# Reordering projection tiles, the first output tiles and the last residual parts in an 8-core transformer kernel

## The edit

Four edits. The string that orders the 26 projection tiles is another one: the same tiles, with the short latent ones at other places. `first_out` begins with tile 1 of the output projection, where it began with tile 0. The stage "dn" behind the attention counts as following a near stage, so its tiles 2 and 3 have `behind` 4 in place of 2. For the last two residual tiles of the three near "dn" stages with `st.last`, DVE makes `residual_lo` ahead of the weight splits of that tile.

```diff
@@ -163,7 +163,7 @@
         if st.near and kind in ("gu", "dn"):
-            follows = stages and stages[-1].near
+            follows = stages and (stages[-1].near or stages[-1].kind == "attention")
             for n, t in enumerate(tiles):
                 t.bank, t.behind = t.o // 2 % 2, 4 if n >= 4 or follows else 2
@@ -215,7 +215,7 @@
     tiles += [short[name[0]](int(name[1])) for name in
-              "K0 V0 Q0 v0 K1 r0 k0 V1 v1 Q1 r1 k1 K2 v2 q0 V2 k2 Q2 v3 q1 K3 k3 V3 Q3 q2 q3".split()]
+              "K0 V0 Q0 K1 r0 v0 V1 k0 Q1 K2 r1 v1 V2 k1 Q2 K3 q0 v2 Q3 k2 q1 V3 v3 q2 k3 q3".split()]
@@ -935,10 +935,10 @@
                     if m == len(items):
-                        first_out(0, (0, 1, 2, 4))
+                        first_out(1, (0, 1, 2, 4))
                     if m == len(items) + 2:
-                        first_out(0, (3, 5))
-                        first_out(1, (0, 1, 2, 3, 4, 5))
+                        first_out(1, (3, 5))
+                        first_out(0, (0, 1, 2, 3, 4, 5))
@@ -1598,6 +1598,10 @@
+                    if st.last and st.near and d >= KD - 2:
+                        residual_lo(st.norm, d, True)
+                        splits.upto(t.last_unit)
+                        continue
                     splits.upto(t.last_unit)
                     if st.last:
                         residual_lo(st.norm, d, st.near)
```

## The computation

```python
h = h + 0.5 * swiglu(rms_norm(h, ffn1_norm[l]), ffn1_w_gate[l], ffn1_w_up[l], ffn1_w_down[l])
hn = rms_norm(h, mix_norm[l])
# l == 0: ab_mixer;  l == 1: swa_mixer
h = h + mixer(hn)
h = h + 0.5 * swiglu(rms_norm(h, ffn2_norm[l]), ffn2_w_gate[l], ffn2_w_up[l], ffn2_w_down[l])
```

## Where the time went without the edit

| | |
|---|---|
| median of 3 runs | 1054.46 us (1054.04, 1054.46, 1070.63) |
| profiled execution | 1051.05 us, span of its slowest core (core 5) 1049.2 us |
| spans of the 8 cores | 1034.4 to 1049.2 us |
| granted clock | 0.993 to 0.995 on six cores, 0.981 and 0.979 on cores 4 and 5 |
| PE | 1012.9 us busy, 97% of the span |
| DVE | 605.1 us, 58% |
| ACT | 419.5 us, 40% |
| POOL | 150.4 us, 14% |

### One profiled run, no edit

How to read it: one execution, slowest core, us unless ns; L and a number is a source line. 1 busy time by engine, 2 the same in 40 slices (tenths; PEclk the granted TensorE clock), 3 DMA queues, 4 the chain that set the end, 5 groups by cost and what they waited for, 6 DMA issues and landing times.

```text
span 1049.2 us, 17876 instructions; the slowest of 8 cores (1034.4 to 1049.2 us)
## 1 busy us (share of the span) xinstructions
PE 1012.9 (97%) x7350; PEld 940.0 (90%) x7350; DVE 605.1 (58%) x914; ACT 419.5 (40%) x735; POOL 150.4 (14%) x159
## 2 busy tenths in 40 slices
PE   5999999999999999999899999999999999997998
PEld 5999999999999999999767799999999999974652
DVE  5544442344444556467565689778889779863000
ACT  5332321132222223133254466556566556643110
POOL 0000000000000222100001144224334224320000
PEclk9999999999999999999999999999999999998887
DMA  8523222323222222123201399977667768889980
GB/s 258 161 82 101 82 84 98 101 81 101 84 98 86 97 81 83 39 86 106 81 1 41 98 298 338 319 268 221 198 211 238 222 208 272 294 256 342 325 300 10
DMA packets 48833, 169.17 MB, mean 161 GB/s; under 512 B 5488, under 2 KB 7792, under 8 KB 48624
## 3 DMA queue, kind: packets, MB, share of 16 engines
q1 hardware_dynamic: 48608, 167.90, 49.8%
q10 hardware_dynamic: 144, 0.13, 0.0%
HBM read 167.75 MB, written 0.26 MB: 160 GB/s over the span
## 4 chain that ended last, share of the span: by engine, by line
PE 83%; issue 8%; DVE 6%; ACT 1%; DMA 1%; POOL 0%; SPq 0%; POOLq 0%; DVEq 0%; ACTq 0%
PE tile L680 43%; PE tile L688 21%; PE tile L690 10%; DVE w_lo L1455 2%; PE tile L970 2%; PE aux L911 2%; DMA h<-x_t 1%; DVE xg_near L1469 1%; PE tile L879 1%; PE aux L698 1%; PE aux L899 1%; PE aux L712 1%; DVE neg_max L1704 0%; DVE h L1589 0%; PE aux L824 0%
## 5 line engine op out<-in xcount | busy, mean ns | idle before, releaser
L680 PE MATMUL tile<-xg,w_hi 128*128 128x264 f32 x1760 | 289.6, 287 | 13.2 <-DVE xg L1469 12.4
L680 PEld LDWEIGHTS tile<-xg,w_hi 128*128 128x128 f32 x1760 | 245.4, 190 | 14.4 <-issue 13.6
L1159 ACT ACTIVATE w_hi<-raw 128x1024 fp32r<-128x1024 f32 (+1 forms) x131 | 129.2, 988 | 296.3 <-PE tile L680 286.3
L688 PE MATMUL tile<-xg_near,w_hi 128*128 128x416 f32 x720 | 217.3, 367 | 1.3 <-DVE xg_near L1469 1.3
L690 PE MATMUL tile<-xg_near,w_lo 128*128 128x208 f32 x720 | 186.0, 258 | 0.0
L680 PE MATMUL tile<-xg,w_lo 128*128 128x264 f32 x880 | 177.7, 284 | 0.0
L1455 DVE TENSOR_TENSOR w_lo<-raw,w_hi 128x1024 fp32r<-128x1024 f32 (+1 forms) x131 | 152.7, 1166 | 30.2 <-ACT w_hi L1159 28.2
L688 PEld LDWEIGHTS tile<-xg_near,w_hi 128*128 128x128 f32 x720 | 134.9, 187 | 2.8 <-DVE xg_near L1469 2.0
L690 PEld LDWEIGHTS tile<-xg_near,w_lo 128*128 128x128 f32 x720 | 137.2, 191 | 0.0
L680 PEld LDWEIGHTS tile<-xg,w_lo 128*128 128x128 f32 x880 | 136.4, 189 | 0.0
L680 PE MATMUL tile<-act_all,w_hi 128*128 128x264 f32 x704 | 113.8, 283 | 0.0
(11 more groups left out here) (285 smaller groups left out, 1195.8 us busy)
## 6 DMA issues: line engine op xcount, KB each, us to landing
raw<-w_gu SPq DMA_DIRECT2D x64, 512.0 KB, 3.8
raw_more<-w_gu SPq DMA_DIRECT2D x61, 512.0 KB, 5.4
raw_more<-w_dn SPq DMA_DIRECT2D x34, 512.0 KB, 4.9
raw<-w_dn SPq DMA_DIRECT2D x32, 512.0 KB, 3.8
raw_held<-w_gu SPq DMA_DIRECT2D x30, 512.0 KB, 8.2
raw<-w_ab SPq DMA_DIRECT2D x17, 512.0 KB, 3.7
raw_held<-w_dn SPq DMA_DIRECT2D x12, 512.0 KB, 11.3
raw<-w_abo SPq DMA_DIRECT2D x8, 512.0 KB, 3.9
```

Source lines behind the costliest of these rows:

```text
L680: mm = pe.matmul(pair[:, bank, 0:HALF_T], wt, x[:, part, bank * HALF_T:(bank + 1) * HALF_T], start=start and n == 0, stop=stop and n == 2)
L688: pe.matmul(ps[:, 0:2 * NEAR].rearrange("p (c n) -> p c n", c=2), wh, x[:, :, 0:NEAR], start=start, stop=False)
L1159: act.activation(hi, raw, ACT.Copy).then_inc(hi_ready, 1)
```

## Expected

PE, busy for 97% of the span, was taken as the bound, so only its waits could be won. Terms of -0.6, -0.15 and -0.5 gave -1.25 us: from 1054.46 to 1053.2 us, range 1049.5 to 1056.5.

## On the chip

The edit hardly moved the run time (-0.18%).

Over 20 executions each, the median went from 1054.01 to 1052.49 us. The ratio of the changed kernel to the one before is 0.9982, with a 95% interval of 0.9975 to 0.9989: 1.9 us less, between 1.2 and 2.6. (The ratio leaves disturbed executions out; the medians don't.) The forecast was 1.25 us less and 1053.2 us; the measured median is lower partly because the kernel before came out at 1054.01 us over 20 executions, where the forecast started from 1054.46.

What follows compares the result with a forecast made beforehand.

Steps and rivals of the forecast that it cites:

- The bound: All waits of PE within reach of the edits, in projections, output projection's start and stage ends: 6.3 us, 0.6% of the time.
- Projections, -0.6 us: New tile order: PE's waits fall from 3.16 to 2.76 us, plus 0.2 us from an earlier first row maximum.
- Q3 k2 q1 V3 is of the same kinds as the old Q2 v3 q1 K3, which shows no bracket: Projection order: this run of tiles was expected to make PE wait no more than the old one, so nothing was costed.
- The last wait: PE's wait ahead of the first scores: to grow from 1.11 to 1.68 us, about 0.2 of it from ACT's copy.
- The 0.2 us for the first row maximum: Start of attention: DVE, without Q3's rotation in front, begins the first row maximum sooner; an estimated gain of 0.2 us.
- Output projection's start, -0.15 us: Tile 1 first and `behind` 4: of 1.30 us 0.15 is left, tile 2's 0.58 us brings nothing; bounds 0 and -1.9.
- Low parts first, -0.5 us: Last two residual tiles: -0.25 us at output projection and next block's end, 0 ahead of window attention; bounds -1.25 and +0.3.
- the bracket ahead of the seventh step: Gate tile behind the output projection: PE's wait of 0.94 us nearly gone, while one for the eighth step grows.
- Rival B: The longer gap ahead of the first scores lowers the clock, costing 1.7 us: 1054.9 us, slower by 0.4; chance 0.14.
- Rival A: The whole of the waits goes, in projections, output projection and low parts: about -5 us, 1049.5 us; chance 0.15.
- Rival C: Nothing changes: DVE's pace and q3's chain eat all that PE wins, 1054.5 us; chance 0.25.
- Rival D: A unit's load or split comes late in the new projection order: 3.7 us once, 1056.9 us; chance 0.04.

## Looking back

### Why the prediction was right, and where not

**The bound.** All that the edits could reach was put at 6.3 us, and the gain at a fifth of it. The measured gain is under a third. PE's idle time from 410 to 780 us went from 11.02 to 10.44 us on the slowest cores; the forecast was to be wrong if it grew, or shrank by more than 3.

**Projections, -0.6 us.** The piece is 0.34 us shorter. Of the steps, three brackets of 0.36 came to the hundredth. "Q3 k2 q1 V3 is of the same kinds as the old Q2 v3 q1 K3, which shows no bracket" failed: a bracket of 0.45 us stands ahead of q1. The pattern of kinds was the same, but not what stood on ACT and DVE before that tile: ACT's copy of v2, held by K3's rotation, in place of a copy of V2 that waited for no rotation. I did not write these two queues out. The last wait was forecast at 1.68 and measured 1.47, since the 0.2 us for ACT's copy didn't come. So the brackets fell by 0.16 us and not by 0.4, and that the piece lost 0.34 is in part luck: 0.18 of it comes from steps that I didn't cost. The 0.2 us for the first row maximum failed wholly (1.47 against 1.49 us). From the start of the scores to the L899 ahead of the output projection both kernels take 62.69 us, so the attention gave nothing.

**Output projection's start, -0.15 us.** 0.18 was measured. The step "of the 1.30 us 0.15 is left" was the heart of it, with the new wait put at about 1.1 us, against 1.02 in the trace. It was right for the reason given: DVE's split stands 66.57 us behind the first scores in both kernels, and L1749 right behind it. The gain at the first matmul is 1.54 us, not 1.30, since a bracket is counted from the modelled end of L899, which lies 0.24 us later than PE could have gone on. The wait ahead of tile 2 was costed at nothing for the reason that the trace gives: DVE sets the pace.

**Low parts first, -0.5 us.** Measured -0.28 and -0.30, against twice 0.25. The offsets came out at 1.42, 3.32 and 4.74 us where 1.42, 3.36 and 4.78 were forecast. One of the signs missed: the bracket ahead of the seventh step was to be nearly gone, and it grew from 0.94 to 1.20 us, beside the one of 0.67 for the eighth. The part of tile 6 came 0.94 us sooner after its L1589, but PE came sooner still, by what it no longer lost at the start of the output projection. The term of the output projection's start had said so ("PE runs further ahead and waits for the same DVE at the stage's end"), and the sign left it out. Whether POOL or the split gets in first was the open choice between 0.25 and 0.75. Two splits beside POOL took 1.66 and 1.65 us, so it was 0.25, and the row of before that decided it was the right one to take. The Trainium skill's GPSIMD Engine Reference (Specifications) names contention with VectorE instructions of two SBUF inputs; by that rule the trace agrees at both places. Ahead of the window attention the forecast was 0 and the piece is unchanged at 159.19 us; the split there took 1.65 us too, and no wait of PE for it shows.

**Rival B**, a clock that falls in the longer gap ahead of the scores, didn't come. In the changed kernel, where the gap is longest, the first scores run at full clock on all eight cores, as the equal pieces of 63.16 us show. It was the kernel before that had the fall, on four of its eight cores, with the shorter bracket. The windows of core 0, before:

```profile
514.00:518.00 4.00, 2.74 (x10) 2.07 (x11) 3.04 (x9) 1.63 (x2) 0.00 (x0) 0.79 0.01 4
518.00:522.00 4.00, 3.84 (x15) 2.02 (x14) 1.42 (x2) 1.48 (x4) 0.00 (x0) 0.79 0.00 0
```

The last three columns are the granted clock, the DMA share and GB/s. The average of 0.79 over both is a stretch at half clock within full clock, which are the levels of 1.2 and 2.4 GHz. On that core the first two L879 took 1.22 us, against 0.68 on core 5, and the second piece took 66.30 us instead of 64.70: 1.6 us for a fall, where the rival had 1.7. "Waits of 1.1 us left the scores fast before" was the wrong step: it was read on the slowest core alone, and four others show the opposite (cores 0, 2, 3 and 6; 1, 4, 5 and 7 bear it out). That the changed kernel had no fall there is luck as far as the forecast goes, since its reason didn't hold.

**Rival A** (about -5 us) is out by the interval. **Rival C** (nothing) is out too: the interval excludes 1, and pieces of eight cores moved together. But C's reason is what took most of the 1.54 us back. **Rival D**: no wait for a load or a split of over 0.5 us stands in the projections.

### The piece that nobody forecast

Up to the transpositions of the window attention (L1069), both kernels take the same time from the statistics: 952.50 - 933.63 = 18.87 us on core 5 before, 951.94 - 933.07 = 18.87 on core 7 of the changed one. PE has waited 4.1 us there. What follows is this; first before, then changed:

```profile
952.50 3.84 PE L1069 MATMUL aux<-con,e_swa 128*128 128x128 f32 x16 [4.09 <-DVE e_swa L1853]
956.42 2.64 PE L1079 MATMUL tile<-pt_swa,sv 128*64 128x256 f32 x16
```

```profile
951.94 3.69 PE L1069 MATMUL aux<-con,e_swa 128*128 128x128 f32 x16 [4.09 <-DVE e_swa L1857]
955.86 1.95 PE L1079 MATMUL tile<-pt_swa,sv 128*64 128x256 f32 x16 [0.23 <-DVE pt_swa L1863]
```

And the windows of the same two cores, before and changed:

```profile
953.00:957.00 4.00, 3.92 (x19) 2.90 (x19) 1.68 (x5) 2.63 (x10) 0.00 (x0) 0.50 1.03 336
```

```profile
953.00:957.00 4.00, 3.77 (x25) 2.85 (x24) 1.38 (x5) 2.56 (x8) 0.00 (x0) 0.71 1.01 352
```

The same matmuls run at half clock throughout these 4 us in the one, and for part of them in the other. The clock came back earlier, counted from the same point of the program, and the products of L1079 took 1.95 instead of 2.64 us. The other cores agree: the granted clock from 945 to 965 us is 0.82 or 0.83 on all eight before, and now 0.91 or 0.87 on the four whose piece is short (24.54 us) against 0.83 or 0.79 on the four whose piece is long (0.87 and 0.79 where the lower clock of the last piece begins inside the window). Core 1, before and changed:

```profile
945.00:965.00 20.00, 14.90 (x81) 8.20 (x80) 7.18 (x21) 8.11 (x29) 0.00 (x0) 0.83 0.99 339
945.00:965.00 20.00, 14.63 (x84) 8.48 (x84) 7.31 (x21) 8.36 (x32) 0.00 (x0) 0.91 1.00 334
```

Nothing in the order of instructions differs there. Whether the edits moved it, through the time at which PE's earlier waits lie, or whether it changes from one execution to the next, stays open: there is one profiled execution of each kernel. It is about a third of the measured gain, if it is there in every run. Without it the first five pieces give 1.09 us, a little under the interval's lower bound of 1.2. So the forecast of 1.25 us is near what its four edits are seen to do; that it is also near the measured 1.9 needs this piece, or the clock, which it had not in its sum.

### What to carry to other kernels

When an engine at 97% waits for another one's queue, follow the wait to the queue's own period before you price its removal: here 1.54 and 0.58 us were taken away, and 0.18 us arrived. When you move a short operation ahead of a long one, count what the long one will now run beside, and what the engine waits for when the long one no longer covers it; 0.94 us became 0.29. And measure edits of this size between two instructions that both kernels have, on all cores, since a page of the slowest core shows none of it. Look at the granted clock of each core in each piece, too: a fall costs more here than the order of instructions gained.

### What was unexpected in the hardware

- One kernel's cores differ by falls of the clock in different places: ahead of the first scores on four of eight cores before and on none now, and about the start of the output projection on none before and two now (34.40 against 32.80 us). The window of core 5, changed, there:

```profile
588.00:592.00 4.00, 4.00 (x17) 3.90 (x16) 0.00 (x0) 0.00 (x0) 0.00 (x0) 0.57 0.34 115
```

  PE was busy through these 4 us, and the wait of 1.02 us lies ahead of them. Such a fall costs 1.5 to 1.7 us, more than the 1.09 us of the first five pieces.
- A split of 128x1024 that meets a POOL addition takes 1.65 us instead of 1.23 when it starts 0.05 us behind it, and 1.70 at 0.02 us.
- The bracket ahead of a matmul understates a wait, by 0.24 us at the output projection, since the ends of the matmuls ahead of it are modelled.
- In the last piece, from 965 to 1030 us, cores of one execution differ by a granted clock of 0.81 against 1.00, two of them slow before and four now, and not the same ones. It costs 13 to 14 us, and it alone decides which core is the slowest.
